# A recurrent mixer's input stage: order of splits, low-rank mixes, the gate's first product and a chunk's decay

## What was changed

Five edits, all for the join ahead of the recurrent mixer and the mixer's input stage:

1. In the join, ScalarE writes the spread rows `rb` ahead of its two `split_hi`, and VectorE no longer makes its two `split_lo`; these now follow the mixes and low parts of k in the input stage.
2. The products of `wa1` with `mu` (the dx part of the low-rank mixes) go from ScalarE (16 activations of 128x64 in the input stage) to GpSimd (2 products of 128x512), ahead of the last two steps of the feed-forward. The tanh comes after the fifth of eight high parts.
3. The gate's first product is turned over: instead of `g1` stationary and 256 tokens moving (16 matmuls), `xg` is stationary and 160 columns of `g1` move (16 matmuls), with tokens on partitions; its sigmoid is written by tokens, and turned back after unit 15 with 2 transposes, 2 matmuls and 2 copies.
4. The decay of a chunk is taken from `winc`, the exponentials already there, by 16 transposes of 128x128 and 4 copies, instead of 16 products of 2 columns and one exponential.
5. Waits follow: the wait on the chunk's decay moves from ahead of unit 16 to behind unit 15.

```diff
@@ -495,6 +495,8 @@
         if self.plain is None:
             while self.made_high < KT:
                 self.high(act)
+        if self.plain is not None:
+            self.rows_out(act)
         if not self.units_first:
             self.units_hi(act)
         if self.post is not None:
@@ -503,7 +505,7 @@
                 self.nc.scalar.activation(self.y_junk[:, t, :], c.x[:, t, :], ACT.Square, scale=float(D) ** -0.5,
                                           accum_out=self.parts[:, t:t + 1]).then_inc(s["post_squares"].sem, 1)
             c.split_hi(act, self.first_unit + AHEAD)
-        elif self.spread and not self.rows_late:
+        elif self.spread and not self.rows_late and self.plain is None:
             self.rows_out(act)
 
     def rows_out(self, act):
@@ -607,6 +609,8 @@
             self.means(dve)
         while self.made_low < KT:
             self.low(dve)
+        if self.plain is not None:
+            return
         if not self.units_first:
             c.split_lo(dve, self.first_unit + BEFORE)
         if self.post is None:
@@ -701,7 +705,8 @@
                 stage.tensor(pe)
 
 
-def ffn_stage(c, join, out):
+def ffn_stage(c, join, out, aside=None):
@@ -800,6 +805,8 @@
         with pool.Fori(0, LOOPS) as i:
             pool_step(pool, i, 2)
             pool_step(pool, i, 3)
+        if aside:
+            aside(pool)
         pool_step(pool, None, FT - 2)
         pool_step(pool, None, FT - 1)
 
@@ -1627,9 +1634,12 @@
     return units.rearrange("p a (b s) -> p (a b) s", s=S)
 
 
-def rwkv_load_stage(c):
+def rwkv_load_stage(c, mu_col):
+
 
     c.lora_in = c.single("lora_in")
+    c.mu_made = c.single("mu_made")
+    wa1, wa1_mu = (c.work[:, i, :].rearrange("p (k n) -> p k n", k=KT) for i in (11, 10))
 
     def sync(sp):
         def load(out, name):
@@ -1641,7 +1651,16 @@
         load(c.work[:, 6:8, :].rearrange("p a n -> p (a n)")[:, 0:1280], "g1")
         load(c.const[:, 384:1024], "rmask")
 
-    return Stage(sync)
+    def mix_weights(pool):
+        pool.wait_ge(c.lora_in.sem, c.lora_in.at(80))
+        for n in range(2):
+            part = slice(n * 64, (n + 1) * 64)
+            mus = c.cols[:, mu_col + (3 + n) * KT:mu_col + (4 + n) * KT]
+            last = c.nc.gpsimd.tensor_tensor(wa1_mu[:, :, part], wa1[:, :, part],
+                                             mus.unsqueeze(2).to_broadcast([P, KT, 64]), ALU.mult)
+        last.then_inc(c.mu_made.sem, 1)
+
+    return Stage(sync), mix_weights
 
 
 def rwkv_in_stage(c, join, mu_col, recurrence):
@@ -1658,6 +1677,7 @@
     g1 = c.work[:, 6:8, :].rearrange("p a n -> p (a n)")[:, 0:1280].rearrange("p (k n) -> p k n", k=KT)
     w2, a2 = c.work[:, 9, :], c.work[:, 8, :]
     gT, tT, aT = (c.work[:, 19, i * S:(i + 1) * S] for i in range(3))
+    g_tok = [c.work[:, 19, t * S:t * S + 160] for t in range(NT)]
     f, sig, rate = (c.work[:, i:i + 2, :] for i in (12, 14, 16))
     winv, winc, wexc, kk, tmp = (c.work[:, i:i + 2, :] for i in (8, 6, 4, 10, 8))
     r, k, b, v = winc, f, rate, c.work[:, 2:4, :]
@@ -1671,11 +1691,12 @@
     first = join.take_units(count)
     order = c.dve_order
     s = c.marks("mix_", {
-        "rows": 96, "ones": 1, "mu_made": 1, "dx": 4, "mixed": KT + 5, "high": KT + 4, "low": KT + 4, "narrow": 3, "narrow_act": 3,
-        "a_act": 1, "wide": 2, "wide_out": 2, "cum": 3, "decay": 4, "value": 10, "squared": 1, "ss": 1, "rinv": 1})
+        "rows": 96, "ones": 1, "dx": 4, "mixed": KT + 5, "high": KT + 4, "low": KT + 4, "narrow": 3, "narrow_act": 5,
+        "a_act": 1, "wide": 2, "wide_out": 2, "cum": 3, "decay": 7, "value": 10, "squared": 1, "ss": 1, "rinv": 1})
     FIRST_ROWS, ALL_ROWS = 32, 64
-    MIX_G, WA_LOW, W_ACT, CUM, CUM_EX, CHUNK_SUM = KT + 1, 1, 1, 1, 2, 3
-    W_INV, W_INC, W_EXC, CHUNK_DECAY = 1, 2, 3, 4
+    MIX_G, WA_LOW, G_LOW, G_TURNED, W_ACT, G_ACT, G_OUT = KT + 1, 1, 2, 3, 1, 3, 5
+    CUM, CUM_EX, CHUNK_SUM = 1, 2, 3
+    W_INV, W_INC, W_EXC, CHUNK_DECAY = 1, 2, 3, 7
     F_MADE, RATE, KK, K_MADE, NORMAL, R_MADE, RK = 1, 2, 6, 7, 8, 9, 10
     NEXT = {"k": 0, "r": KT, "v": KT + 2}
     c.v_out = c.single("v_out")
@@ -1706,7 +1727,6 @@
             if m == 12:
                 sp.wait_ge(*at("value", KK))
                 sp.dma_start(c.work[:, 18, :], c.dram["rrows"][2, :, :]).then_inc(s["rows"].sem, 16)
-                sp.wait_ge(*at("narrow_act", 3))
                 sp.wait_ge(*at("wide", 2))
                 sp.dma_start(c.work[:, 19, 512:768], c.dram["smask"][:, :]).then_inc(s["rows"].sem, 16)
         unit_done(c, sp, first + count - 1)
@@ -1717,7 +1737,7 @@
         for i in range(KT):
             join.tile_there(pe, i)
             nc.tensor.matmul(c.bank[3][:, 0:S], wa1[:, i, :], hT[:, i, :], start=i == 0, stop=False)
-        pe.wait_ge(*at("mu_made", 1))
+        pe.wait_ge(c.mu_made.sem, c.mu_made.at(1))
         for i in range(KT):
             if i % 4 == 0:
                 pe.wait_ge(*at("dx", 2 + i // 2))
@@ -1729,8 +1749,6 @@
                 pe.wait_ge(*at("decay", W_INC))
             if m in (8, 10):
                 pe.wait_ge(*at("low", KT + m // 2 - 3))
-            if m == 16:
-                pe.wait_ge(*at("decay", CHUNK_DECAY))
             if m in (16, 18):
                 pe.wait_ge(*at("low", KT + 2 + m // 2 - 7))
             bank = (K_BANKS, R_BANKS, K_BANKS)[i]
@@ -1747,15 +1765,13 @@
             if m == 3:
                 pe.wait_ge(*at("wide_out", 2))
                 pe.wait_ge(*at("mixed", MIX_G))
-                for j in range(KT):
-                    last = nc.tensor.matmul(c.bank[4][:, 0:S], g1[:, j, 0:P], xg[:, j, :], start=j == 0, stop=j == KT - 1)
-                last.then_inc(s["narrow"].sem, 1)
-                for j in range(KT):
-                    last = nc.tensor.matmul(c.bank[5][96:128, 0:S], g1[:, j, P:160], xg[:, j, :],
-                                            start=j == 0, stop=j == KT - 1)
+                for t in range(NT):
+                    for j in range(KT):
+                        last = nc.tensor.matmul(c.bank[4 + t][:, 0:160], xg[:, j, t * P:(t + 1) * P], g1[:, j, :],
+                                                start=j == 0, stop=j == KT - 1)
                 last.then_inc(s["narrow"].sem, 1)
             if m == 4:
-                pe.wait_ge(*at("narrow_act", 3))
+                pe.wait_ge(*at("narrow_act", G_ACT))
                 for q in range(4):
                     last = nc.tensor.matmul(c.bank[4 + q][:, :], incl, quad(sig, q), start=True, stop=True)
                 last.then_inc(s["cum"].sem, 1)
@@ -1768,10 +1784,19 @@
                 pe.wait_ge(*at("decay", W_EXC))
                 for p in range(PAIRS):
                     for t in range(NT):
-                        last = nc.tensor.matmul(c.bank[0][:, 4 * p + 2 * t:4 * p + 2 * t + 2],
-                                                sig[:, t, p * P:(p + 1) * P], incl[:, CHUNK - 1:P:CHUNK],
-                                                start=True, stop=True)
+                        last = nc.tensor.transpose(c.bank[p // 2][:, (2 * (p % 2) + t) * P:(2 * (p % 2) + t + 1) * P],
+                                                   winc[:, t, p * P:(p + 1) * P], c.ident)
                 last.then_inc(s["cum"].sem, 1)
+            if m == 15:
+                pe.wait_ge(*at("decay", CHUNK_DECAY))
+                for t in range(NT):
+                    tok = slice(t * P, (t + 1) * P)
+                    nc.tensor.transpose(c.bank[1][:, tok], g_tok[t][:, 0:P], c.ident)
+                    last = nc.tensor.matmul(c.bank[3][96:128, tok], g_tok[t][:, P:160], c.ident,
+                                            start=True, stop=True)
+                last.then_inc(s["narrow"].sem, 1)
+            if m == 19:
+                pe.wait_ge(*at("narrow_act", G_OUT))
             if m == 19:
                 pe.wait_ge(*at("value", R_MADE))
                 for j in range(4):
@@ -1809,17 +1834,12 @@
         last.then_inc(c.v_out.sem, 1)
 
     def scalar(act):
-        act.wait_ge(c.lora_in.sem, c.lora_in.at(80))
-        for i in range(KT):
-            for n in range(2):
-                last = nc.scalar.activation(wa1_mu[:, i, n * 64:(n + 1) * 64], wa1[:, i, n * 64:(n + 1) * 64], ACT.Copy,
-                                            scale=mu(3 + n, i))
-        last.then_inc(s["mu_made"].sem, 1)
         for i in range(KT):
             act.wait_ge(*at("mixed", i + 1))
             nc.scalar.activation(c.act_hi[:, i, :], mixed[:, i, :], ACT.Copy).then_inc(s["high"].sem, 1)
-        act.wait_ge(*at("narrow", WA_LOW))
-        nc.scalar.activation(tT[0:64, :], c.bank[3][0:64, 0:S], ACT.Tanh).then_inc(s["narrow_act"].sem, 1)
+            if i == 4:
+                act.wait_ge(*at("narrow", WA_LOW))
+                nc.scalar.activation(tT[0:64, :], c.bank[3][0:64, 0:S], ACT.Tanh).then_inc(s["narrow_act"].sem, 1)
         for m in range(count):
             c.split_hi(act, first + AHEAD + m)
             if m in (1, 2):
@@ -1830,10 +1850,9 @@
```

(25 more changed lines are left out.)

## The program it belongs to

```python
def rwkv7_mixer(h, v_first, vres, mu, w_in, w0, w1, w2, a0, a1, a2, g1, g2,
                k_k, k_a, r_k, lnx, w_out):
    dx = jnp.pad(h, ((0, 0), (1, 0), (0, 0)))[:, :-1] - h
    x_rkv = h[:, :, None, :] + dx[:, :, None, :] * mu[:3]
    rkv = jnp.einsum('bsnd,nde->bsne', x_rkv, w_in)
    xw = h + dx * mu[3]
    xa = h + dx * mu[4]
    xg = h + dx * mu[5]
    zw = (w0 + jnp.tanh(xw @ w1) @ w2).astype(f32)          # w1: 1024 x 64
    decay = jnp.exp(-jnp.exp(-jax.nn.softplus(-zw) - 0.5))
    a = jax.nn.sigmoid(a0 + (xa @ a1) @ a2)                 # a1: 1024 x 64
    g = jax.nn.sigmoid(xg @ g1) @ g2                        # g1: 1024 x 160
    ...
    y = wkv7_scan(rh, heads(decay), kh, vh, -kk, kk * ah)   # done in chunks of 64 tokens
```

## The kernel as it stood

| what | value |
|---|---|
| median of three runs | 2205.34 us |
| the profiled execution's own time | 2206.7 us |
| its span | 2204.8 us |
| TensorE matmul busy | 2125.8 us (96%) |
| VectorE, ScalarE, GpSimd busy | 1520.7, 1153.5, 352.7 us |
| stretch 1736 to 1756 us (join, first mixes) | TensorE 14.20 of 20.00 us busy, granted clock 0.91 |
| stretch 1756 to 1782 us (low-rank products, units of k) | TensorE 26.00 of 26.00, clock 1.00 |
| stretch 1782 to 1808 us (rest of k, r) | TensorE 26.00 of 26.00, clock 1.00 |
| stretch 1808 to 1848 us (rest of r, v) | TensorE 40.00 of 40.00, clock 0.96 |

### One profiled run, no edit

One profiled execution on the slowest core, in us unless ns is written; L12 is line 12 of the kernel. 1 busy time (PEld: TensorE's weight loads), 2 busy tenths in 40 slices (PEclk: granted clock), 3 DMA queues, 4 the chain that ended last, 5 costly groups with the idle time before them and its releaser, 6 DMA issues.

```text
span 2204.8 us, 38908 instructions
## 1 busy us (share of the span) xinstructions
PE 2125.8 (96%) x13508; PEld 1807.4 (82%) x13508; DVE 1520.7 (69%) x2388; ACT 1153.5 (52%) x1986; POOL 352.7 (16%) x449
## 2 busy tenths in 40 slices
PE   8999899999999899999999999999999899889998
PEld 7888778887888678888887988888788678768886
DVE  6666956667667956666667757666766777677666
ACT  5445745445456644455455446446645554445445
POOL 1111111112111111112111001111211102301111
PEclk9999999999999999999999999999999999999999
DMA  6555426555555336555556555556555441115553
GB/s 246 199 184 182 139 91 206 186 196 171 187 184 191 131 99 202 184 181 189 183 190 220 191 172 162 192 185 235 182 186 185 164 133 63 61 68 191 193 184 123
DMA packets 104110, 375.53 MB, mean 170 GB/s; under 512 B 11696, under 2 KB 12208, under 8 KB 104016
## 3 DMA queue, kind: packets, MB, share of 16 engines
q1 hardware_dynamic: 104016, 374.24, 50.9%
HBM read 373.15 MB, written 1.05 MB: 170 GB/s over the span
## 4 chain that ended last, share of the span: by engine, by line
PE 82%; DVE 10%; ACT 4%; issue 2%; POOL 1%; DMA 1%; SPq 0%; DVEq 0%; ACTq 0%; POOLq 0%
PE bank L843 27%; PE bank L847 14%; PE bank L186 12%; PE bank L187 11%; PE bank L188 11%; DVE w_lo L180 3%; DVE work L1358 1%; ACT w_hi L173 1%; ACT act L462 1%; PE bank L376 1%; PE bank L2060 1%; DMA work<-pt_dram 1%; ACT work L424 0%; DVE act L567 0%; PE bank L2043 0%
## 5 line engine op out<-in xcount | busy, mean ns | idle before, releaser
L843 PE MATMUL bank<-act,w_hi 128*128 128x512 f32 x2816 | 709.3, 394 | 3.7 <-ACT w_hi L173 2.2
L843 PEld LDWEIGHTS bank<-act,w_hi 128*128 128x128 f32 x2816 | 519.6, 190 | 107.4 <-DVE act L567 3.0
L757 DVE TENSOR_TENSOR w_lo<-raw,w_hi 128x1024 fp32r<-128x1024 f32 x432 | 502.8, 1219 | 3.3
L748 ACT ACTIVATE w_hi<-raw 128x1024 fp32r<-128x1024 f32 x432 | 425.0, 1050 | 2.4
L847 PEld LDWEIGHTS bank<-act,w_lo 128*128 128x128 f32 x2816 | 385.0, 191 | 27.8
L847 PE MATMUL bank<-act,w_lo 128*128 128x256 f32 x2816 | 393.1, 282 | 0.0
L180 DVE TENSOR_TENSOR w_lo<-raw,w_hi 128x1024 fp32r<-128x1024 f32 x248 | 295.1, 1220 | 70.6 <-ACT w_hi L173 70.4
L813 DVE TENSOR_TENSOR work<-bank,work 128x256 f32<-128x256 f32 x176 | 74.7, 424 | 386.4 <-ACT work L775 386.4
L790 POOL TENSOR_TENSOR work<-work,rb 128x256 f32<-128x256 f32 x176 | 129.6, 736 | 1048.2 <-DVE work L810 1046.2
L186 PE MATMUL bank<-w_hi,g_hi 128*128 128x512 f32 x704 | 277.1, 394 | 0.8
L187 PE MATMUL bank<-w_lo,g_hi 128*128 128x512 f32 x704 | 276.0, 392 | 0.0
(11 more groups left out here) (278 smaller groups left out, 2222.1 us busy)
## 6 DMA issues: line engine op xcount, KB each, us to landing
raw<-w_dram SPq DMA_DIRECT2D x680, 512.0 KB, 4.4
work<-rows_dram SPq DMA_DIRECT2D x13, 512.0 KB, 6.5
work<-rrows_dram SPq DMA_DIRECT2D x5, 512.0 KB, 3.3
x<-x_dram SPq DMA_DIRECT2D x2, 512.0 KB, 4.0
out<-x SPq DMA_DIRECT2D x4, 256.0 KB, 2.1
work<-g_dram SPq DMA_DIRECT2D x1, 640.0 KB, 9.9
work<-dist_dram SPq DMA_DIRECT2D x2, 256.0 KB, 5.3
work<-ws_dram SPq DMA_DIRECT2D x1, 512.0 KB, 8.5
```

Of the source, the lines that this page charges most:

```text
L748: nc.scalar.activation(c.w_hi[:, n % RING, :], c.raw[:, n % RING, :], ACT.Copy).then_inc(c.hi_ready, 1)
L757: nc.vector.tensor_tensor(c.w_lo[:, n % RING, :], c.raw[:, n % RING, :], c.w_hi[:, n % RING, :].bitcast(F32), ALU.subtract).then_inc(c.lo_ ...
L843: nc.tensor.matmul(bank[:, :], c.w_hi[:, slot(m), k * P:(k + 1) * P], c.act[:, k, :, :], start=k == 0, stop=False)
```

## On the chip

Change in run time: -0.27%.

The changed kernel takes 2202.51 us (median of 10 runs, 2200.55 to 2203.16), the kernel before 2208.57 (median of 10 runs, 2203.42 to 2212.36). The ratio is 0.9973, 95% interval 0.9964 to 0.9983: faster by 0.27%, or 6.0 us. The forecast was 8.7 us, from a median of 2205.34 that three runs had given.

A forecast was written before the change was run, and what follows sets the result against it. The prediction took TensorE to bound the stage, ahead of 1756 us waiting on a ScalarE and VectorE chain. Terms 3.5 + 2.6 + 3.3 - 0.7 gave 8.7 us, hence 2196.6 us, 2193 to 2202 for 8 times in 10.

The forecast's parts named there:

- The start: 3.5 us said: Front of the join and input stage: moved splits and an earlier tanh were to gain 3.5 us.
- the start gains 0.5 + 2.3 + 0.7: ScalarE's splits off the path to rb 0.5 us, VectorE's splits off the path to dx 2.3, earlier tanh 0.7.
- The gate's product: 2.6 said: Gate's first product on TensorE: 32 passes of 160 columns instead of 256 were to gain 2.6 us.
- 3.6 + 3.6 less 4.5: Gate's first product: 3.6 + 3.6 us for 2 x 16 passes of 256 columns, 4.5 for 32 of 160.
- The chunk's decay: 3.3 said: Transposes replacing the 2-column products on TensorE were to gain 1.6 us, the lost slow tail 1.7, together 3.3.
- 8 at 0.2: Slow tail behind the 2-column products: 8 matmuls at 0.2 us extra each were to go, counted as 1.7 us.
- Turning the gate's values back: 0.7 said: Turning the gate's hidden values back was to cost 0.7 us.
- r has about 2 us of slack left: VectorE's chain to key and receptance moves along with ScalarE's exponentials; the receptance r keeps about 2 us of slack.

## Afterwards

### Why the forecast was right in its direction and too large

The kernel became faster by 6.0 us (ratio 0.9973, 0.9964 to 0.9983) and not by 8.7; its 2202.51 us lie just above the stated range of 2193 to 2202. The miss has two parts: the gain was 2.7 us less than said, and the median of three runs from which it was taken off, 2205.34, was 3.2 us under the 2208.57 of ten.

The main cause of what was measured is less matmul time, and an earlier start, in a stage that TensorE bounds for the most part. The stretch from the start of the join (ScalarE's first square of the feed-forward's result) to the next stage, the solve, went from 115.83 to 109.04 us, 6.8 less. The gate's product by tokens is the largest part: with it alone put back, the stretch was 2.9 us longer. With the chunk's decay alone put back it was 2.5 longer, with the order of the splits alone put back 1.7. The three sum to 7.1, a little more than 6.8, since what each gives depends on which of the others are there. These are readings of one execution each. In the kernel's time, the three put back alone cost 3.9, 1.0 and 1.0 us in the medians, with intervals that overlap with the changed kernel's.

Point by point:

- **The start: 3.5 us said, 2.6 measured. The step that failed is "the start gains 0.5 + 2.3 + 0.7"** (spread rows sooner, VectorE's two splits out of the way of dx, the tanh sooner). It took the whole chain of ScalarE and VectorE as TensorE's time. The forecast left out TensorE's clock. In the changed kernel it is at 0.50 over the first low-rank product (the one with the normalised rows), which takes 5.38 us instead of 3.69, so TensorE, no longer VectorE, is the last to be ready for the second one (the one with dx, "the dx part"). In the old order such a fall is hidden: with the splits put back the product took 5.38 us too, and the dx part started at 16.04 us as before. With TensorE's idle time filled by 26 added transposes the clock stayed at 1.00, the product took 3.69 us and the dx part started at 13.24 us, so 16.04 less 13.24 gives just the 2.8 us that 0.5 + 2.3 had said; the gate's product then started 3.8 us earlier than before the change. The Trainium skill, in "TensorE: Matmul & The Clock Gate", section "What's actually happening", describes a gate that passes either half or all of the clock's pulses; the trace agrees in its two levels, 0.50 and 1.00. That filling helps was shown for the changed kernel alone, in one traced execution: in the kernel before, the same transposes only moved the fall behind the wait for dx. What puts the fall at one place of the join and not at another stays open. In the one traced execution of the kernel before it lay over the join's transposes, and with the splits alone put back it lay over the product.
- **The gate's product: 2.6 said, 2.9 measured.** It holds TensorE for 4.23 us instead of 7.12. The 32 passes of 160 columns start 0.135 us apart where 0.14 was said, and the forecast's own 3.6 + 3.6 less 4.5 is 2.7. What follows it comes no sooner than before: the running sums start 2.85 us behind the product, and 2.86 with the old product put back.
- **The chunk's decay: 3.3 said, 3.4 measured on TensorE** with the 2-column products alone put back. Transposes in their place gave 1.8 (3.48 us against 1.67). The other 1.6 is the slow matmuls behind the 2-column products (8 at 0.2, which the forecast put at 1.7). They were there when the products were put back, but in one of three executions with such products the clock did not fall, so this half is likely, not certain, in each run. In none of the five executions with the transposes did it fall there.
- **Turning the gate's values back: 0.7 said, 1.1 measured** (the first turns start 16.64 us behind the chunk's decay with it; without it 16.56, of which 1.0 was a wait for VectorE). It costs the stage almost nothing, 0.1 us, since VectorE would have been waited for.
- **The second step that failed is "r has about 2 us of slack left"**, which let the whole 3.3 - 0.7 through. It looked at the wait for r (the receptance), and not at VectorE's copies out of PSUM behind it. VectorE runs without a pause from 1814.9 us to the end of the stage, and this work, which goes back to ScalarE's exponentials, starts 5.5 us earlier than before. TensorE gets 7.7 us ahead and then waits for VectorE's copy: the stage ends 6.8 us earlier, and 0.9 is given back. Moving one product of 2.28 us behind the copies took the wait away, 0.6 us at the end of the stage, but the solve then waited 1.4 us for VectorE, and the time did not fall (2203.66 us).
- So the sum 3.5 + 2.6 + 3.3 - 0.7 = 8.7 came out in the stage as 2.6 + 2.9 + 2.2 - 0.9 = 6.8, where 2.2 is the chunk's decay with the turning back paid. The start is 0.9 short by the clock and the end 0.9 by VectorE's copies; the middle terms differ by 0.1 together.
- Of the 6.8 us of the stage the kernel's time shows 6.0. In the two profiled executions less is left: the changed kernel is 6.5 us ahead at the start of the solve (1848.41 against 1841.89 us), 5.0 in a later join (1988.57 against 1983.60), and 4.3 at the end (spans of 2204.8 and 2200.5). What takes this away behind the stage was not tested and stays open. The fall of the clock at the end is not it, as both executions have one there and TensorE's work is done by then.

### What to carry to other kernels

When a wait ahead of the bounding engine is removed, look at what that wait was hiding, slow matmuls at half the clock included, since the gain ends where the next engine is ready. When one engine's work in a stage shrinks by several microseconds, follow the next busy engine through to the end of the stage, to its last copy out of the buffers and not only to its first result. The small float32 product paid here by its moving columns, 0.225 us a pass at 256 and 0.135 at 160, and as much for 32 stationary columns as for 128 (3.6 us each for 16 passes); so it was worth having 256 tokens stationary and 160 columns moving, though the result must be turned back, as that fell where another engine was waited for.

### What the runs showed of the hardware

- In this stage the clock fell to 0.50 for about 3.4 us at a time, and 16 passes that take 3.69 us took 5.38 under it. In the same join it fell at 1736 us in the traced execution of the kernel before, at 1741 to 1744 in the changed kernel and with four single edits of it, and at 1751 with filled waits in the kernel before; with filled waits in the changed kernel it did not fall.
- It also fell behind 32 back-to-back passes of 2 columns, where the trace shows TensorE 100% busy: in the kernel before, and with these products put back, but not in the third execution that had them. Behind 16 transposes of 128x128 in their place it fell in none of five.
- VectorE's product of two SBUF operands of 128x512 and GpSimd's of the same kind delay each other, and the second to start pays. At the same place of the solve GpSimd's product had started 0.1 us earlier in one of the eight traces, and VectorE's took 1.73 us instead of 0.69. In the other seven VectorE's had started 0.1 us earlier and took its 0.69, and GpSimd's took 1.72 to 1.73 instead of 1.28. The Trainium skill, "SBUF — State Buffer", in its terms, says of the port pair that VectorE and GpSimd arbitrate for that the loser "fully blocks"; the extra 1.04 and 0.45 us fit that roughly, and no run here isolated it.
